# Encoder block on eight cores: the first transfers of x and of the weights, whole instead of in halves

**Trace summary.** One profiled execution on the slowest core, in us unless ns is written; L12 is line 12 of the kernel. 1 busy time (PEld: TensorE's weight loads), 2 busy tenths in 40 slices (PEclk: granted clock), 3 DMA queues, 4 the chain that ended last, 5 costly groups with the idle time before them and its releaser, 6 DMA issues.

```text
span 789.8 us, 8188 instructions; the slowest of 8 cores (782.0 to 789.8 us)
## 1 busy us (share of the span) xinstructions
PE 625.9 (79%) x2933; PEld 276.3 (35%) x2933; DVE 128.0 (16%) x216; ACT 107.4 (14%) x183; POOL 16.3 (2%) x26
## 2 busy tenths in 40 slices
PE   7999999999999989997667767666666666666664
PEld 6646555554344554332112221111111111111233
DVE  4744174440311002010000001000000000000112
ACT  4722221111422130020011000000000000000101
POOL 2110001000000000000000000000000000000000
PEclk9999999999999999999999999999999999999998
DMA  8999999999999989999999999999999999999995
GB/s 238 329 339 336 341 333 310 320 329 332 343 340 342 333 278 314 340 338 344 332 335 345 338 344 332 339 338 341 341 334 340 337 335 336 341 337 337 317 339 188
DMA packets 37333, 258.78 MB, mean 328 GB/s; under 512 B 4272, under 2 KB 4656, under 8 KB 6832
## 3 DMA queue, kind: packets, MB, share of 16 engines
q1 hardware_dynamic: 37008, 258.08, 96.9%
q10 hardware_dynamic: 288, 0.18, 0.1%
HBM read 257.72 MB, written 0.52 MB: 327 GB/s over the span
## 4 chain that ended last, share of the span: by engine, by line
DMA 43%; PE 36%; SPq 17%; issue 1%; DVE 1%; ACT 0%; DVEq 0%; ACTq 0%
DMA raw<-stream 21%; PE ps L569 17%; SPq L511 16%; DMA w_slot<-stream 6%; DMA late<-stream 5%; DMA x<-stream 5%; PE ps L638 3%; PE ps L639 3%; PE ps L640 3%; PE ps L827 2%; PE ps L801 2%; DMA prob_slot<-stream 2%; DMA sq_slot<-stream 2%; DMA ckv_t<-stream 2%; DMA q_abs<-stream 1%
## 5 line engine op out<-in xcount | busy, mean ns | idle before, releaser
L569 PE MATMUL ps<-raw,h_f 128*64 128x512 f32 x320 | 79.3, 613 | 37.9 <-DMA raw<-stream 37.9
L569 PE MATMUL ps<-raw,x_g 128*64 128x512 f32 x304 | 69.8, 598 | 0.0
L569 PE MATMUL ps<-raw,h_act 128*64 128x512 f32 x160 | 39.1, 602 | 22.1 <-DMA raw<-stream 22.1
L569 PEld LDWEIGHTS ps<-raw,h_f 128*64 128x64 f32 x320 | 23.1, 138 | 88.5 <-issue 88.5
L1518 DVE SCALAR_TENSOR_TENSOR g_work<-ps,rstd_wo,g_work 128x256 f32<-128x256 f32 x11 | 5.3, 484 | 205.6 <-ACT g_work L1183 205.6
L569 PEld LDWEIGHTS ps<-raw,x_g 128*64 128x64 f32 x304 | 20.1, 136 | 41.0 <-issue 40.9
L1183 ACT ACTIVATE g_work<-ps,rstd_wo 128x256 f32<-128x256 f32 x11 | 5.2, 473 | 209.9 <-PE ps L569 209.9
L638 PE MATMUL ps<-xs,w_hi 128*128 128x512 f32 x64 | 26.8, 419 | 2.5 <-DVE w_lo L1239 2.5
L638 PE MATMUL ps<-xs,w_split 128*128 128x512 f32 x64 | 26.1, 408 | 3.2 <-DVE xs L1302 3.2
L569 PEld LDWEIGHTS ps<-raw,h_act 128*64 128x64 f32 x160 | 11.2, 136 | 48.6 <-issue 48.6
L1498 DVE TENSOR_TENSOR res<-ps,res 128x512 f32<-128x512 f32 x4 | 2.8, 692 | 146.0 <-PE ps L569 146.0
(11 more groups left out here) (322 smaller groups left out, 737.0 us busy)
## 6 DMA issues: line engine op xcount, KB each, us to landing
raw<-stream SPq DMA_DIRECT2D x129, 1024.0 KB, 19.1
late<-stream SPq DMA_DIRECT2D x19, 1024.0 KB, 24.2
x<-stream SPq DMA_DIRECT2D x17, 1024.0 KB, 28.9
own_slot<-stream SPq DMA_DIRECT2D x13, 1024.0 KB, 16.8
w_slot<-stream SPq DMA_DIRECT2D x10, 1024.0 KB, 22.9
sq_slot<-stream SPq DMA_DIRECT2D x9, 1024.0 KB, 26.5
work<-stream SPq DMA_DIRECT2D x9, 1024.0 KB, 26.1
ckv_t<-stream SPq DMA_DIRECT2D x8, 1024.0 KB, 22.3
```

The lines of the kernel that those rows point to most:

```text
L569: last = mm(acc(c)[rows, :], stationary[:, kt, :], weights[:, k * N:(k + 1) * N], start=j == 0, stop=j == units_of(c) - 1)
```

**Timings so far.**

- time, median of 3: 786.44 us (786.25 to 787.15)
- the profiled execution: 791.6 us, span 789.8 us (8 cores: 782.0 to 789.8 us)
- busy over the span: PE 79%, PEld 35%, DVE 16%, ACT 14%, POOL 2%
- DMA: 258.78 MB in 37333 packets, mean 328 GB/s
- packets by size: under 2 KB 4656, under 8 KB 6832
- GB/s in 0 to 20, 20 to 40, 40 to 60 us: 239, 329, 339
- GB/s in 2 us slices from 0 to 20 us: 0 142 184 271 311 252 277 324 313 322
- PE busy in 0 to 20, 20 to 40, 40 to 60 us: 14.68, 18.09, 20.00 us
- the chain that ended last: DMA 43%, PE 36%, the queue of SyncE 17%

**Reference program.**

```python
def reference(x, p, g_mix, w_in, ...):           # x (1, 512, 2048) f32, w_in (2048, 6720)
    u = rmsnorm(h, g_mix[i])
    z = u @ w_in[i]
    qa, ka, va, cq, ckv, kr, ga, gb = jnp.split(z, SPLITS, axis=-1)
    ...                                            # q/k norms, axial rotary
    oa = block_attention(qa, ka, va)               # 8 heads, 2 kv heads, 128 wide
    ya = oa @ w_a_out[i]
    ...                                            # latent attention from cq, ckv, kr
    yb = ob @ w_b_out[i]
    merged = jax.nn.sigmoid(ga) * ya + jax.nn.sigmoid(gb) * yb
    h = h + merged @ w_o[i]
    gu = rmsnorm(h, g_ffn[i]) @ w_gate_up[i]       # (2048, 2 * 5632)
    h = h + (jax.nn.silu(g_) * u_) @ w_down[i]
    e = rmsnorm(p[i] @ w_ple_proj[i], g_ple_post[i])
    h = h + jax.nn.sigmoid(rmsnorm(h, g_ple[i]) @ w_ple_gate[i]) * e
    return rmsnorm(h, g_final)
```

**Modification.** SyncE fetches the four arrays of x and the first two blocks of weights with one transfer each, of 128 rows x 8 KB, where each had two of 128 rows x 4 KB. The order was c0 first half, x_0, x_1, c1 first half, c0 second half, x_2, x_3, c1 second half; it is c0, x_0, x_1, c1, x_2, x_3. Readers of either half of x_j wait for the one semaphore of that array, and readers of either half of the two blocks for the one of the block's slot. Nothing else differs.

```diff
-FIRST_TILES = RING[:2]
...
-HALVED = FIRST_TILES + RING[-1:]
+HALVED = RING[-1:]
...
-        x_in = [sem(f"x_in{i}") for i in range(8)]
+        x_in = [sem(f"x_in{i}") for i in range(4)]
...
         def x_block(i):
 
-            return (x_0, x_1, x_2, x_3)[i // 2][:, i % 2 * UNIT:(i % 2 + 1) * UNIT], x_in[i]
+            return (x_0, x_1, x_2, x_3)[i // 2][:, i % 2 * UNIT:(i % 2 + 1) * UNIT], x_in[i // 2]
...
         @block.sync
         def _(sp):
-            def load_x(i):
-                o, loaded = x_block(i)
-                sp.dma_start(o, x[i // 2][:, i % 2 * UNIT:(i % 2 + 1) * UNIT]).then_inc(loaded, 16)
+            def load_x(j):
+                sp.dma_start((x_0, x_1, x_2, x_3)[j][:, 0:BLOCK], x[j][:, 0:BLOCK]).then_inc(x_in[j], 16)
...
-            load_half(FIRST_TILES[0], 0)
-            for i in range(4):
-                load_x(i)
-            load_half(FIRST_TILES[1], 0)
-            load_half(FIRST_TILES[0], 1)
-            for i in range(4, 8):
-                load_x(i)
-            load_half(FIRST_TILES[1], 1)
+            load(RING[0])
+            for j in range(2):
+                load_x(j)
+            load(RING[1])
+            for j in range(2, 4):
+                load_x(j)
             sp.dma_start(rc[:], rows_cols).then_inc(tables_in, 16)
             sp.dma_start(p_t[:], p_own).then_inc(p_in, 16)
             for b in RING[2:]:
                 load(b)
```

**After the run.** The edit hardly moved the run time (+0.22%).

The changed kernel takes 788.87 us (median of ten; 787.84 to 790.14 without one disturbed run of 809.91 us, which the ratio leaves out), the kernel before 786.61 us in the same comparison. The ratio is 1.0022, 95% interval [1.0014, 1.0031]: slower by 1.7 us (1.1 to 2.4); the plain medians lie 2.3 us apart. I had forecast 785.2 us.

The account below looks back on a forecast made before the run. It took TensorE's progress from about 33 to 316 us to bound the kernel; 1.1 us earlier, perhaps 1 us more from faster packets, less 0.9 us for slow pace, gave 786.4 - 1.2 = 785.2 us, range 782.8 to 788.6.

Parts of the forecast that it names:

- TensorE's lateness arrives almost whole: First four half tiles: what they gain or lose reaches the end almost whole, as TensorE works without pause from about 33 to 316 us.
- the pause at 30 us: Second block's last half, read only at 30.07 us before: c1's second half would follow without the pause, 1.1 us earlier.
- the reference: End of c1's second half in the kernel before, put at about 40.6 us, against 39.5 us after the change.
- My own terms: Start of the kernel: 1.1 us earlier, perhaps 1 us more from faster packets, 0.9 us off for slow pace; net 1.2 us.
- the last x land near 28 us: Start: x lands last, near 28 us; four tiles at 0.7 us conversion each feed c0's second half, ending near 33.9 us.
- its move: First product of TensorE: would move from 11 us to about 15 us, as first weights and first x come later.
- The low pace: First products after the longer pause: 0.9 us subtracted for the chance; worst case 24 at 0.43 us, 4.5 us more, 788.6 us.
- Faster transfers: Transfers at 4 to 20 us: perhaps 1 us more gained if 8 KB packets move at 330 GB/s, not 282.

**Why the prediction was wrong.**

**The main cause.** The change puts more bytes ahead of what TensorE needs first, so its first product comes 2.5 us later (10.94 to 13.42 us, means of eight cores on one chip), and almost nothing later gives that back. The waits after it shrink by 1.3 us (1.31 to 0.04 us), but after the longer pause more products run at the low pace, 9.5 of 120 against 2.1, which takes about 1.4 us; 0.4 us of these sums is left unassigned. TensorE reaches the first wide layer at 43.90 us where the kernel before reaches it at 41.65 us, and this lateness goes to the end: 1.9 us more time there (1.2 to 2.6), 1.7 us in the first comparison. The 41.65 us come from a run of the kernel before with TensorE alone held up for 2.68 us at 35 us and no transfer changed, with these 2.68 us taken off; that kernel took 3.1 us (2.2 to 4.1) longer, which shows that a late TensorE is paid for at the end. The first pair of traces shows a smaller difference, 43.3 and 43.9 us, but its trace of the kernel before is of an execution 5 us over its median; the size of the lateness therefore rests on one pair of traces.

**Bytes ahead of the first product.** Before, half a block of weights and half an array of x, 1.0 MB, had to land. With x whole it is 1.5 MB and the time rose by 0.17%; with the weight blocks whole, 1.5 MB and 0.31%; with all in halves and only the new order, 1.5 MB and 0.25%; with the full change 2.0 MB and 0.22 to 0.24%. Their intervals overlap, and the parts don't add up. Which part costs most stays open. On core 0 the first x was read at 9.19 us with halves and at 12.40 us whole. By the Trainium skill, DMA: Bandwidth & Descriptors, section "Why a DMA increments its semaphore by 16 and not by 1", only the full count means that all data has landed. The trace agrees as far as it goes: the readers wait for the full count, and no tile of x_0 is read before 12.40 us.

**That TensorE's lateness arrives almost whole, through a chain that lies on TensorE to about 316 us.** Right: from the first wide layer to the products with the wv blocks it takes 237.34 to 237.41 us on every core of both kernels, and there is the held-up kernel above. On core 0 of the changed kernel the chain stays on TensorE to 349 us.

**That the pause at 30 us goes.** Right on the core of the page: the last split waits for nothing at 27.74 us, and the wide layer starts 1.8 us earlier there (44.26 against 46.07 us); I had said 1.1 us.

**The step that failed: the reference.** I took "c1's second half ends at about 40.6 us before" from one core, the slowest, of one execution of 791.6 us, 5 us over the median of 786.6. In that same profile two cores reached the wide layer at 41.1 us, 5 us ahead of it, with no pause at 30 us; the mean of the cores was 43.3 us there and 41.65 us in the second trace. So the pause that the change removes is small elsewhere: waits after the first product are 1.31 us in the mean of the second trace. The later first product is there in both pairs of traces, 2.5 and 2.6 us in the mean. My own terms put the wide layer of the changed kernel 1.2 us ahead of 46.0 us, at 44.8; against 41.65 us that is about 3 us slower, where 2.25 were measured.

**What the changed kernel's start hangs on.** I had the last x land near 28 us and feed c0's second half, to end at 33.9 us and c1's at 39.5. On core 0 the last x was being converted at 25.27 us, before TensorE came to it, and c0's and c1's second halves ended at 32.9 and 38.5 us. After its first product TensorE waits for nothing (0.04 us in the mean), so there the first product's own time, and not x's last transfer, sets when the wide layer begins. I had named its move (11 to about 15 us; on that core it came at 14.14 us), but my sum had no term for it.

**The low pace.** I set 0.9 us aside for it. It came: at 14.14 us, after a pause of 5.60 us, the products took 0.43 us until about 18.3 us, then 0.24 us. Taking it away gave nothing that could be measured, though. With the pause filled by products on constants the first products ran at the upper pace, and the time still rose by 0.24%, since TensorE then waited up to 1.56 us (ahead of its product at 21.84 us on one core; 1.30 us in all in the mean of the cores) for the first half of c1, which comes with the first 3.0 MB before and, as part of the whole block, with the first 4.0 MB after. A gain of up to 0.9 us, an estimate from the intervals of the two times, isn't excluded, so neither is my 0.9 us.

**Faster transfers.** They came, less than I had said, and didn't shorten the time. In 4 to 20 us the rate rose from 285 to 305 GB/s (means of the cores) and not from 282 to 330; in the first 20 us it rose from 246 to 265 GB/s, in the next 20 us from 330 to 338. Between 120 and 200 us it fell from 331 to 322 GB/s, while the queue waited for slots (65 of the 80 us on one core, before and after). The Trainium skill, DMA: Bandwidth & Descriptors, section "Bandwidth", advises transfers of 1 MiB or more for most of the peak rate. By that rule the change is faster; the traces agree on the rate and not on the time.

**What to carry to other kernels.**

At the start of a kernel, count the bytes that must land before the first product and before each stage behind it, not the rate: larger transfers can run faster and still start the work later. Removing a pause helps only the cores and runs that had it, so look at all cores, and compare the profiled execution's time with the median, before taking one core's pause as the price. Where memory slots come free by the progress of compute, transfers that get ahead are stopped later, and compute lost at the start can be lost at the end: here 2.68 us of it cost 3.1 us (2.2 to 4.1).

**What the runs showed that I had not expected.**

- Cores with the same code differ by 5 us at 46 us in one execution: 41.07 to 46.00 us at the first wide layer before, 43.31 to 44.25 us after. That the coarser transfers make the cores even isn't shown: on the other chip they spread over 2.3 us with the change (42.62 to 44.88 us) and over 2.5 us without it (42.95 to 45.40 us, TensorE held up).
- Filling the pause took the low pace away and gave no measured time back; the wait for the next block took its place.
